# A two-layer RWKV-7/Hyena step on one core: two more input tiles inside the scan, compact head norms, a reordered opening

### What does this kernel compute?

```python
proj = h @ lp['w_in']                     # h: 256 tokens x 1024, w_in: 1024 x 5504
p_r  = p_r + mu0 * (prev(p_r) - p_r) + mu1 * (next(p_r) - p_r)
kk   = heads(k * k_k);  kk = kk * rsqrt(max(sum(kk * kk, -1), 1e-24))     # per head of 64
for d in (0, 1):                          # two scan directions
    y_d, s_d = wkv_scan(r, decay, k_d, v, kk, a, s0[d], reverse=(d == 1))
y32  = y_0 + y_1
y_n  = (y32 - mean) * rsqrt(var + GN_EPS) # per head
y_a  = (y_n * gn_w + gn_b + bonus) * (sigmoid(g_low) @ g2)
z, *gates = split(short_conv(p_h))        # Hyena
for n in range(2):                        # the FFT is done with DFT matrices
    z = gates[n] * (irfft(rfft(z) * kf[n]) + skip[n] * z)
merged = sigmoid(g_a) * (y_a @ w_pa) + sigmoid(g_b) * (z @ w_pb)
x = layer_norm(ALPHA * x + gate1 * (merged @ w_o)); x = layer_norm(ALPHA * x + gate2 * ffn(x))
```

### What does the change do?

Six edits are made together. (1) Input tiles 19 and 20 become fill of the scan; their raw products stay in PSUM banks 0 and 1 until after the barrier, and the `w_ada` tiles are spread over 12 gaps. (2) The sums of squares per head are written as 128 rows x 256 instead of 128 x 1024 elements, the square root and reciprocal work on that, and eight matmuls with a broadcast column of the identity spread the result. (3) The gating of y_a leaves GpSimd for ScalarE and VectorE; the filter's constants are loaded before the scan ends. (4) The two sines of the filters move ahead into the input tiles. (5) The sum and difference of the spectrum products are left to PSUM accumulation. (6) In the opening, the mask constants are loaded as bytes, the first two tiles of `w_in` are loaded and split before the last two of `w_ada`, and the first transposes of X and the parameters come ahead of them.

```diff
+EARLY = ADA_HEAD - 2
+HELD_TO = 21
-    return {... "c_masks": f4(masks), "c_level": f4(level),
+    return {... "c_masks": masks.astype(np.uint8), "c_level": level.astype(np.uint8),
...
     for j in range(ADA_HEAD):
         sched.append(("ada", 0, j))
-        sched += [("row", 0, j)] if j else [("row", 0, j), ("bias",)]
-    sched += [("line", 0), ("consts",), ("turn", 0), ("params", 0), ("col", 0), ("barrier",)]
+        sched += {0: [("bias",)], EARLY - 1: [("consts",), ("params", 0), ("first_turn",), ("row", 0, 0)],
+                  EARLY: [("row", 0, 1)]}.get(j, [])
+    sched += [("line", 0), ("turn", 0), ("col", 0), ("barrier",)]
...
-        sched += [("in", l, i) for i in range(5)] + [("keys", l), ("in", l, 5), ("key_norms", l), ("in", l, 6)]
+        sched += [("in", l, i) for i in range(3)] + [("sine", l, 0), ("in", l, 3), ("sine", l, 1), ("in", l, 4), ("keys", l)]
+        sched += [("in", l, 5), ("key_norms", l), ("in", l, 6), ("kk_scale", l)]
         sched += [("values", l), ("in", l, 7), ("wprep", l), ("barrier",)]
...
-        gaps = ([2] * 10 + [4], [2, 1, 2, 1, 2, 1, 2, 1, 2, 1, 1])[l]
-        for i in range(8, FILL_TO):
+        gaps = ([2] * 12 + [0], [2, 1, 2, 1, 2, 1, 2, 1, 2, 1, 1, 0, 0])[l]
+        for i in range(8, HELD_TO):
...
-        fill[-1][1].extend((2 + q, ("split", l, FILL_TO + q // 4, q % 4)) for q in range(8))
...
-        rest = [[("part", l, i, 0, 1), ("later", l, i)] for i in range(FILL_TO, 22)]
-        sched += [("barrier",), ("sine", l, 0), ("gn", l, 0), rest[0][0], ("sine", l, 1), rest[0][1], ("gn", l, 1),
-                  ("filter", l, 0), rest[1][0], ("filter", l, 1), ("gn", l, 2), rest[1][1],
-                  ("turn_z", l), ("filter", l, 2), ("gn", l, 3), ("filter", l, 3)]
-        sched += [("conv", l, 0), ("conv", l, 1)]
+        sched += [("barrier",), ("gn", l, 0), ("filter", l, 0), ("gn", l, 1), ("later", l, 19), ("gn", l, 2), ("filter", l, 2)]
+        sched += [("gn", l, 3), ("later", l, 20), ("turn_z", l), ("filter", l, 1), ("filter", l, 3)]
+        sched += [("conv", l, 0), ("gating", l), ("conv", l, 1)]
...
-            elif in_scan(kind, i):
-                bank_of[n] = 0
-                last_in_bank[n] = held.get(0)
+            elif kind == "in" and 8 <= i < HELD_TO:
+                bank_of[n] = int(i == HELD_TO - 1)
+                last_in_bank[n] = held.get(bank_of[n])
...
+            def head_rows(src, which, bank):
+                for b in range(4):
+                    last = mm(PS[32 * b:32 * b + 32, bank, 0:TOK], HEAD[:, which, 48:80], src[:, b, :], start=True, stop=True)
+                return last
+            def head_spread(bank):
+                for b in range(4):
+                    for hh in range(2):
+                        one = IDENT[:, 32 * b + 16 * hh:32 * b + 16 * hh + 1].broadcast_to([P, HD])
+                        last = mm(PS[HD * hh:HD * hh + HD, bank + b // 2, (b % 2) * TOK:(b % 2 + 1) * TOK], one, NRM[:, :],
+                                  start=True, stop=True)
+                return last
...
             def values(l):
...
-                steps(dve.reciprocal(TMP2[:, :, :], TMP2[:, :, :]))
-                steps.wait()
-                tt(KK[:, :, :], KK[:, :, :], TMP2[:, :, :], ALU.mult).then_inc(ev("kk_dve"), 1)
...
                 elif part == 3:
-                    dve.wait_ge(ev("gn_act"), 3 * l + 3)
-                    dve.reciprocal(TMP2[:, :, :], TMP2[:, :, :]).then_inc(ev("gn_dve"), 1)
+                    dve.wait_ge(ev("gn_ps"), 5 * l + 5)
+                    tt(two(YT[:, :, :]), two(YT[:, :, :]), PS[:, 2:4, :], ALU.mult).then_inc(ev("gn_dve"), 1)
+            def gating(l):
+                dve.wait_ge(ev("gn_act"), 5 * l + 5)
+                steps.wait()
+                steps(tt(YT[:, :, :], YT[:, :, :], BONUS[:, :, :], ALU.add))
+                steps.wait()
+                tt(YT[:, :, :], YT[:, :, :], GATE[:, :, :], ALU.mult).then_inc(ev("ya"), 1)
...
-                        mm(out, PAB[:, g, 0, b * P:(b + 1) * P], DFT[:, 4, :], start=True, stop=False)
-                        last = mm(out, PAB[:, g, 1, b * P:(b + 1) * P], DFT[:, 5, :], start=False, stop=True)
+                        mm(out, PAB[:, g, 0, c], DFT[:, 4, :], start=True, stop=False)
+                        mm(out, CT1[:, g, c], DFT[:, 4, :], start=False, stop=False)
+                        mm(out, PAB[:, g, 1, c], DFT[:, 5, :], start=False, stop=False)
+                        last = mm(out, CT2[:, g, c], DFT[:, 5, :], start=False, stop=True)
...
-                    steps(tt(CT1[:, g, :], zi, ki, ALU.mult))
+                    steps(stt(CT1[:, g, :], zi, -1.0, ki, ALU.mult, ALU.mult))
                     steps(tt(PAB[:, g, 1, :], zr, ki, ALU.mult))
-                    steps(tt(CT2[:, g, :], zi, krb, ALU.mult))
-                    steps.wait()
-                    steps(tt(PAB[:, g, 0, :], PAB[:, g, 0, :], CT1[:, g, :], ALU.subtract))
-                    tt(PAB[:, g, 1, :], PAB[:, g, 1, :], CT2[:, g, :], ALU.add).then_inc(ev("spectrum"), 1)
+                    tt(CT2[:, g, :], zi, krb, ALU.mult).then_inc(ev("spectrum"), 1)
```

More of the change, by code:

```diff
@@ L190, in needed @@
             if piece[0] == "part":
-                return piece[3] == 0 and item[0] == "split"
+                return piece[3] == 0 and (item[0] == "split" or piece[2] == HELD_TO - 1)
             g = group_of(piece[1], piece[2])
@@ L420, in build @@
         TMP2 = at(22016, "TMP2", [P, 4, TOK])
-        TMP3 = at(18944, "TMP3", [P, 4, TOK])
+        TMP3 = at(20992, "TMP3", [P, 4, TOK])
         YAH = at(22016, "YAH", [P, 4, TOK], F32R)
         YAL = at(23040, "YAL", [P, 4, TOK], F32R)
-        BONUS = at(4096, "BONUS", [P, 4, TOK])
+        BONUS = at(0, "BONUS", [P, 4, TOK])
         GATE = at(23040, "GATE", [P, 4, TOK])
[L427 to L431, removed]
+        F3 = at(15872, "F3", [HID, 4, DR])
+        HS = at(3840, "HS", [P, 4, DR])
+        CT1 = at(1024, "CT1", [P, G, DR])
+        CT2 = at(2048, "CT2", [P, G, DR])
+        WINDOW = at(17920, "WINDOW", [P, 2, DR])
         YBH = at(5120, "YBH", [P, 4, TOK], F32R)
         YBL = at(6144, "YBL", [P, 4, TOK], F32R)
-        HD1 = at(24576, "HD1", [HID, 2, T])
+        HD1 = at(24576, "HD1", [HID, T])
+        HD2 = at(27136, "HD2", [HID, T])
+        NRM = at(7936, "NRM", [P, TOK])
         HDT = at(24832, "HDT", [HID, 2, T])
@@ L490, in build @@
         number = {t: n for n, t in enumerate(tiles)}
+        order = list(range(NT))
+        order[EARLY:ADA_HEAD + 2] = [ADA_HEAD, ADA_HEAD + 1] + order[EARLY:ADA_HEAD]
+        ring_no = {n: q for q, n in enumerate(order)}
         def opening(tile):
@@ L679, in _ @@
         def _(sp):
-            for n in range(NT):
-                if n >= RING:
-                    old = n - RING
+            for q, n in enumerate(order):
+                if q >= RING:
+                    old = order[q - RING]
                     if split(old):
@@ L795, in _ @@
                     keys_of(l, b)
-                stage_wait(("scan", l, 7, STEPS - 1))
-                for x in range(2):
-                    pool.wait_ge(ev(f"state_out{x}"), 16 * 4 * (l + 1))
+                pool.wait_ge(ev("y_added0"), 4 * (l + 1))
+                pool.wait_ge(ev("state_out0"), 16 * 4 * (l + 1))
                 pool.dma_start(WINDOW[:, :, :], A["c_window"]).then_inc(f3_in, 16)
                 pool.dma_start(F3[:, :, :], A["hy_f3"][l].rearrange("k (o n) -> k o n", n=DR)).then_inc(f3_in, 16)
-                gating(l)
                 for w in range(2):
@@ L899, in ht, with first_turn, turn_x @@
             def ht(l, w, g):
[L901 to L905, removed]
+                if l + w == 0:
+                    return
+                pe.wait_ge(ev("z"), (2 * l + w - 1) * 2 + g + 1)
+                turn_x(g)
+            def first_turn():
+                pe.wait_ge(ev("params_read"), 1)
+                for g in range(G):
+                    turn_x(g)
+            def turn_x(g):
                 for kb in range(KB):
@@ L912, in key_norms, with kk_scale @@
             def key_norms(l):
-                pe.wait_ge(ev("kk_dve"), 3 * l + 1)
+                pe.wait_ge(ev("kk_dve"), 4 * l + 1)
+                head_rows(TMP, 0, 2).then_inc(ev("kk_norm"), 1)
+            def head_rows(src, which, bank):
                 for b in range(4):
-                    last = mm(PS[:, 2 + b // 2, (b % 2) * TOK:(b % 2 + 1) * TOK], HEAD[:, 0, :], TMP[:, b, :],
-                              start=True, stop=True)
-                last.then_inc(ev("kk_norm"), 1)
+                    last = mm(PS[32 * b:32 * b + 32, bank, 0:TOK], HEAD[:, which, 48:80], src[:, b, :], start=True, stop=True)
[7 more added lines that the diff above has]
+                return last
+            def kk_scale(l):
+                pe.wait_ge(ev("kk_dve"), 4 * l + 3)
+                head_spread(2).then_inc(ev("kk_norm"), 1)
             def wprep(l):
                 pe.wait_ge(ev("wprep_act"), 5 * l + 1)
```

(103 more changed lines are left out.)

89 lines of the change are left out of this document (37 added, 52 removed).

### What did one profiled run look like?

The page is one execution under the profiler, slowest core; times in us unless marked ns, Lnnn a source line. Parts: engine busy times, 40 slices in busy tenths (PEclk is TensorE's granted clock), DMA queues, the critical chain, the costliest instruction groups (busy, mean ns, idle before and its releaser), DMA issues.

```text
span 1912.3 us, 27928 instructions
## 1 busy us (share of the span) xinstructions
PE 1648.5 (86%) x11176; PEld 1435.0 (75%) x11176; DVE 1126.7 (59%) x1608; ACT 765.9 (40%) x1084; POOL 129.1 (7%) x177
## 2 busy tenths in 40 slices
PE   3788899987879997888898986949999999899995
PEld 1767787865769986867787764849999877777894
DVE  0656665547665545745665557555455677787654
ACT  0343333333344434333233341324434566676442
POOL 3011101002020000010111002000000000000000
PEclk9979999989989998968999988959999999999998
DMA  9422534451345554403333331216465788899651
GB/s 319 127 88 88 163 125 152 140 156 66 104 158 181 190 181 137 143 23 109 114 113 112 112 111 44 92 48 195 144 198 167 264 296 304 277 309 306 211 180 52
DMA packets 217376, 301.21 MB, mean 158 GB/s; under 512 B 8443, under 2 KB 172896, under 8 KB 217120
## 3 DMA queue, kind: packets, MB, share of 16 engines
q1 hardware_dynamic: 210032, 286.28, 46.2%
q0 software_dynamic: 4240, 11.42, 2.0%
q10 hardware_dynamic: 2976, 1.73, 0.3%
HBM read 297.83 MB, written 1.57 MB: 157 GB/s over the span
## 4 chain that ended last, share of the span: by engine, by line
PE 61%; DVE 13%; ACT 5%; DMA 5%; issue 4%; ACTq 0%; SPq 0%; DVEq 0%
PE PS L847 9%; PE PS L849 8%; PE PS L848 8%; DVE WL L1765 4%; DMA WRING<-in_exp_w_in 4%; PE PS L1182 3%; PE PS L1184 3%; PE PS L1183 3%; PE PS L1007 2%; PE PS L1010 2%; ACT WH L1428 2%; PE PS L960 2%; PE PS L1337 1%; PE PS L1338 1%; PE PS L1339 1%
## 5 line engine op out<-in xcount | busy, mean ns | idle before, releaser
L1765 DVE TENSOR_TENSOR WL<-WRING,WH 128x1024 fp32r<-128x1024 f32 (+2 forms) x426 | 477.0, 1157 | 364.0 <-ACT WH L1428 360.6
L1428 ACT ACTIVATE WH<-WRING 128x1024 fp32r<-128x1024 f32 (+2 forms) x426 | 409.1, 1001 | 562.6 <-PE PS L849 288.1
L847 PE MATMUL PS<-HTH,WH 128*128 128x256 f32 x1568 | 467.5, 298 | 30.6 <-DVE WL L1774 10.4
L849 PE MATMUL PS<-HTH,WL 128*128 128x256 f32 x1568 | 450.9, 288 | 0.0
L848 PE MATMUL PS<-HTL,WH 128*128 128x256 f32 x1568 | 450.4, 287 | 0.0
L847 PEld LDWEIGHTS PS<-HTH,WH 128*128 128x128 f32 x1568 | 305.5, 195 | 53.0 <-issue 41.1
L848 PEld LDWEIGHTS PS<-HTL,WH 128*128 128x128 f32 x1568 | 306.4, 195 | 1.2 <-issue 0.5
L849 PEld LDWEIGHTS PS<-HTH,WL 128*128 128x128 f32 x1568 | 304.5, 194 | 0.0
L1924 DVE TENSOR_TENSOR YS<-PS,LEVEL 128x512 fp32r<-128x512 f32 x112 | 77.3, 690 | 53.8 <-PE PS L1007 51.2
L1555 ACT ACTIVATE FM<-PS 128x512 fp32r<-128x512 f32 x96 | 57.4, 598 | 127.4 <-PE PS L1010 127.4
L1337 PE MATMUL PS<-WH,XGH 128*128 128x512 f32 (+1 forms) x240 | 91.2, 380 | 2.8 <-DVE WL L1765 2.6
(11 more groups left out here) (392 smaller groups left out, 2636.3 us busy)
## 6 DMA issues: line engine op xcount, KB each, us to landing
WRING<-in_exp_w_in SPq DMA_DIRECT2D x70, 1024.0 KB, 5.4
WRING<-in_w_ada SPq DMA_DIRECT2D x48, 1024.0 KB, 5.4
WRING<-in_w_in SPq DMA_DIRECT2D x42, 1024.0 KB, 6.0
WRING<-in_exp_w_out SPq DMA_DIRECT2D x40, 1024.0 KB, 5.2
WRING<-in_ffn_w_in SPq DMA_DIRECT2D x22, 1024.0 KB, 5.2
WRING<-in_exp_w_in SPq DMA_DIRECT2D x20, 768.0 KB, 4.6
WRING<-in_ffn_w_out SPq DMA_DIRECT2D x11, 1024.0 KB, 4.9
WRING<-in_w_o SPq DMA_DIRECT2D x8, 1024.0 KB, 4.9
```

Source lines behind the costliest of these rows:

```text
L847: mm(out, h[:, kb, c], hi[:, kb, :], start=kb == 0, stop=False)
L849: last = mm(out, s[:, kb, c], hi[:, kb, :], start=False, stop=kb == k - 1)
L1428: fn(half_view(WH, m % 2, n, half), half_view(WRING, n % RING, n, half), ACT.Copy).then_inc(hi_ready, 2)
L1765: tt(half_view(WL, m % 2, n, half), half_view(WRING, n % RING, n, half), half_view(WH, m % 2, n, half).bitcast(F32), ALU.subtract).then_in ...
```

### How fast was the old version?

| | us |
|---|---|
| median of 3 runs (range) | 1915.71 (1905.18 to 1917.38) |
| profiled execution, its own time | 1914.12 |
| its span in the trace | 1912.3 |
| TensorE busy / weight loads | 1648.5 / 1435.0 |
| VectorE busy | 1126.7 |
| ScalarE busy | 765.9 |
| GpSimd busy | 129.1 |
| mean granted TensorE clock | 0.924 |

### Faster or slower?

The kernel now needs 1.2% more time.

The changed kernel takes 1934.03 us (median of 4 runs, 1920.54 to 1942.31) against 1910.45 us before: a ratio of 1.0122, 95% interval 1.0086 to 1.0158. It is slower by 24 us, where 20 to 28 us less had been forecast.

A forecast was written before the change was run, and what follows sets the result against it. TensorE's order of work was taken to set the end, transfers to bound the opening. Opening -7, stage behind the scan -32, scan +16, input tiles +3, with layer 0's remaining wait some -20 to -28: 1890 us, 1866 to 1908 us.

The forecast's parts named there:

- 12 us off per layer up to the first convolution: Stage behind the scan, each layer: moved tiles, vanished wait and shorter reciprocal, less spreading and bare latencies, save 12 us.
- waiting for tile 19 in layer 0: After layer 0's scan: TensorE's 5.5 us wait for the tile and about 2.4 us for its split go.
- norm latencies that the tiles used to hide: Behind the scan: counted with the spreading against the gain, without a size of their own.
- 1.6 forecast: Norm behind the scan: the 6.55 us reciprocal, on a quarter of the elements, takes by estimate 1.6 us.
- 3.7 forecast: Norm behind the scan: eight added spreading matmuls cost 3.7 us, as the eight at 412 us.
- The scan takes back 8 us per layer of 11.5: Scan, TensorE busy 61.02 of 70 us: of 11.5 us moved in, 8 us per layer come back as time.
- The way to the other side that the prediction described: Scan loses some 20 us per layer, bare latencies eat 8 us per layer behind it; about 1922 us; over 1% slower 0.07.
- its own terms (-7, -16, +40, +3): Slower case, whole kernel: opening -7, stage behind the scan -16, scan +40, input tiles +3 us.
- the wait in layer 0: Behind layer 0's scan: the rest of the wait for tile 19, taken off beyond the summed terms.
- 7 forecast: Opening: 1.08 MB fewer transferred save 3.4 us; casts, transposes and parameters leaving its end save 4 us more.
- 4 forecast: Convolutions: four VectorE additions go, one stretched to 2.76 us; with sixteen more matmuls in each, 4 us per layer remain.
- forecast to grow by 1 to 2 us: Input tiles: they pay 1 to 2 us per layer for the spreading and the sines.

### Why was the prediction wrong?

The forecast was 1890 us, within 1866 to 1908 us; the kernel took 1934.03 us.

**The main cause of the slowdown is the order of the work behind the scan, not the work.** The changed kernel spends 44.2 to 47.0 us per layer between the scan and the first convolution. With that order alone put back (filter step 1 and its transform, the bonus product and the mix of tile 20 ahead of the norm's end, every other edit kept) the same stretch takes 30.6 and 30.3 us, and the kernel goes from 1.0122 and 1.0148 times the time before to 0.9949 (0.9908 to 0.9989), each time against the kernel before on the same chip. By these ratios the order costs 1.7 to 2.0%, 33 to 38 us; the two stages show 29 to 31 us of it directly. The profiled execution of the changed kernel is 28 us longer than that of the kernel before, where the prediction's terms add up to 20 us less: of these 48 us the stage makes 31 and the scan 19, and the rest came out 2 us better than forecast.

**"12 us off per layer up to the first convolution": the step that failed.** The stretch from the scan to the first convolution was to get 12 us shorter in each layer; it got 1 to 4 us longer. The size was right for the work: with tiles 19 and 20 moved into the scan and the old norm left as it was, the stretch fell from 42.9 and 42.5 us to 29.9 and 30.3 us, 12 to 13 us per layer. The prediction added up what each engine no longer does. Its terms come to 17 to 21 us per layer (some 8 us of waiting for tile 19 in layer 0, of which TensorE idled 5.3 us, and half of that in layer 1, 11.5 us of matmuls, 1 us on the norm), so 5 to 9 us were set aside, without saying how many, for "norm latencies that the tiles used to hide". But the change also re-ordered the list, which has no term, and in it steps stand behind one another that need not. TensorE then waits 5.9 us for ScalarE to mix a tile whose product is done, because the norm's scaling and a split come first in ScalarE's queue; 5.5 us for a bonus product that used to be made at the start of the norm; and 2.8 us for filter work that used to run beside the norm. The order was there to be read in the whole diff: filter step 1 had moved behind the turn of z and the norm's spreading, and the bonus product behind the row sums.

**The compact norm was priced as a gain, and none shows.** The reciprocal fell from 6.55 to 1.75 us (1.6 forecast) and the spreading took 1.95 us (3.7 forecast). But in the kernel before the reciprocal ended at 448.67 us, beside TensorE's filter and convolution matmuls, and VectorE then waited for TensorE until 449.10 us; the stage did not wait for it. With the tiles moved and nothing else changed, the stage takes 29.9 and 30.3 us; with all of the change and the order put back, 30.6 and 30.3 us. So it is in part luck that the 12 us come out once the order is put back: moving the tiles alone gives all of them.

**Half clock was left out.** With those waits the granted clock of the stage was 0.71 in layer 0, with 27 us at the lower level of 1.2 GHz; before the change it was 7 us of this stage. Filling the waits with 104 matmuls per layer that nobody reads, which leaves 0 to 3 us of the stage at half clock, cut it to 41.2 and 39.5 us: 3 to 6 us per layer are the clock's. The whole kernel took 1.0054 (1.0014 to 1.0095) times the time before, against 1.0148 (1.0071 to 1.0225) without them on the same chip; these intervals overlap, so that it got faster with more work is likely but not shown. The Trainium skill says that TensorE's clock drops to 1.2 GHz when the engine has been idle and returns to 2.4 GHz when it is busy ("TensorE: Matmul & The Clock Gate", section "What's actually happening"). These rows agree, 0.71 with the waits and 0.88 without them; the row of the scan's end below does not, 0.51 while TensorE was counted busy 19.12 of 21 us.

**"The scan takes back 8 us per layer of 11.5": too low.** Seven traces of kernels with the tiles in the scan (the changed kernel twice, tiles alone, idle work, and the three re-ordered ones) average 293.4 us in layer 0 and 273.3 us in layer 1; the two without (before, and the change with the tiles put back) average 269.0 and 267.7 us. That is 24 and 6 us, 15 us per layer on average: more than the 11.5 us of the moved matmuls. TensorE's busy time, 61.02 of 70 us in the middle of the scan before, suggested idle time to be filled; but the fill found little that costs nothing, and layer 0's scan ended with eighths of tile 20 beside a few scan steps, at a clock of 0.51 in the profiled execution (busy times by stretch; the clock is the figure behind the five engines):

```profile
400.00:421.00 21.00, 19.12 (x96) 18.42 (x97) 5.03 (x10) 1.19 (x2) 1.17 (x2) 0.51 0.41 134
```

Three of the seven have such a stretch of 20.5 us at half clock at the end of layer 0's scan, and there that scan takes 297 to 300 us; in the other four it takes 288 to 292 us. So the split between the layers is rough, and why layer 1 pays less is not shown. With the tiles moved alone, loss in the scan and gain behind it about cancel: 1.0023 (0.9984 to 1.0063). The way to the other side that the prediction described had both halves of this: 20 us per layer lost in the scan and 8 us per layer of the gain eaten by bare latencies. Measured were 15 us in the scan, and 14 to 16 us for the order and its half clock. Its 1922 us is also wrongly added up: its own terms (-7, -16, +40, +3) give 20 us more than before, some 1936 us, less up to 8 us for the wait in layer 0.

**What came as forecast.** The opening fell by 8.5 us (7 forecast), and the convolutions by 2 to 3 us per layer (4 forecast), with the additions and the GpSimd gating gone from beside them. The input tiles and the scan's preparation, forecast to grow by 1 to 2 us, took 3.7 us less in layer 0 and 2.3 us more in layer 1; in layer 0 they take 68 to 69 us in three traces of the changed opening and 74 to 75 us in four, with 3 to 9 and with 17 to 21 us at half clock, so 72.0 us before does not tell a price. With the order put back these terms and the scan's price leave 12.8 us by the medians (1912.72 to 1899.92 us), not 20 to 28.

**What stays open.** Which of the single waits is worth how much can't be told apart by sums: moving the mix and the turn alone gave 0 to 3 us per layer, filters, mix and turn together 4 to 7, everything 14 to 16. Nor is it shown why the clock stayed at half through those 20.5 us at the end of the scan, with TensorE busy.

### To carry to other kernels

Taking the two tiles out of the stretch shortened it by 12 to 13 us per layer here as long as the old order stood; the waits came with the new order. So where a list is re-ordered, an estimate has to walk it queue by queue and ask of each instruction what stands ahead of it on its own engine, and which buffer it shares, not only what work left. A faster instruction is worth something only where the stage waited for it. Where several waits stand in a row, undoing part of the order shows little (0 to 3 and 4 to 7 us per layer here, of 14 to 16); undo the whole order in one run before concluding that the order is innocent. And the scan here, in which TensorE was busy 87% of the time, had little free room: price work moved into such a stretch at its full duration.

### What did the runs show of the hardware?

Matmuls with few columns of weights, each written to PSUM partitions of its own, took less time, as if they ran side by side. In the changed kernel, layer 0, four sums of 128 columns of weights over 256 tokens took 1.99 us, the four row sums with 32 columns each took 0.64 us, and eight spreading matmuls with 64 columns each took 1.95 us, all at a granted clock of 1.00 (TensorE's timeline; each of these matmuls counts as two entries):

```profile
424.65 1.99 PE L1067 MATMUL PS<-YT,HEAD 128*128 128x256 f32 x8 [0.55 <-ACTq L1760]
...
430.21 0.64 PE L910 MATMUL PS<-TMP,HEAD 128*32 128x256 f32 x8
...
445.84 1.95 PE L918 MATMUL PS<-NRM,IDENT 128*64 128x256 f32 x16
```

By the Trainium skill, "TensorEngine Tiling (Array Packing)", section "Theoretical Speedup", the speedup is up to 2 times where the small dimension is 64 and up to 4 times where it is 32. The trace agrees, 2.0 times by 2 x 1.99 against 1.95 us, and 3.1 times by 1.99 against 0.64 us.

The prediction's price for the spreading, 3.7 us, came from a row of the kernel before that counts 8 entries in 3.71 us. Those were four matmuls, and they ran at half clock (0.51 from 412.0 to 416.2 us of that trace): the same four take 1.99 us above, at a granted clock of 1.00.

One and the same program varied by 1.1% between executions (1920.54 to 1942.31 us), with a mean granted clock of 0.931 in the shortest and 0.916 in the longest; in the two traces of it the falls to half clock inside the scans come at other places. A difference of one stage is read from its own rows, not from two whole executions.
